# An expert's spare rows ahead of its main products, and gate and up weights loaded behind their own products

**Profile.** One profiled execution on the slowest core, in us unless ns is written; L12 is line 12 of the kernel. 1 busy time (PEld: TensorE's weight loads), 2 busy tenths in 40 slices (PEclk: granted clock), 3 DMA queues, 4 the chain that ended last, 5 costly groups with the idle time before them and its releaser, 6 DMA issues.

```text
span 620.0 us, 9326 instructions
## 1 busy us (share of the span) xinstructions
PE 526.2 (85%) x3626; PEld 392.5 (63%) x3627; DVE 251.0 (40%) x531; ACT 150.9 (24%) x285; POOL 66.9 (11%) x86
## 2 busy tenths in 40 slices
PE   4789958999989987999989897778889998788760
PEld 1789944998989987988675554444455555444310
DVE  2926937688663465414354121111021121111277
ACT  3444339785634422100110000000010010000010
POOL 4161720000000000010002500000010000000300
PEclk9999979999989999999969898998899999898775
DMA  8327891232328857495292599999999999999612
GB/s 221 104 83 214 225 306 43 74 132 84 121 68 285 258 158 249 144 397 219 91 414 78 191 357 394 386 408 410 402 394 390 386 406 418 414 423 423 235 45 85
DMA packets 55102, 157.11 MB, mean 253 GB/s; under 512 B 3542, under 2 KB 36018, under 8 KB 50964
## 3 DMA queue, kind: packets, MB, share of 16 engines
q1 hardware_dynamic: 46464, 135.11, 58.4%
q0 software_dynamic: 4784, 13.52, 7.3%
q10 hardware_dynamic: 3812, 7.88, 3.4%
HBM read 144.71 MB, written 11.78 MB: 252 GB/s over the span
## 4 chain that ended last, share of the span: by engine, by line
PE 71%; DMA 11%; DVE 8%; issue 5%; ACT 4%; SPq 1%; DVEq 0%; ACTq 0%
PE bank L1064 27%; PE bank L853 7%; PE bank L854 7%; PE bank L855 7%; PE bank L1007 7%; DMA expert_slots<-in_w_up 5%; DMA expert_slots<-in_w_branch_rnn 3%; PE bank L1057 2%; DMA expert_slots<-in_w_in 2%; PE bank L834 2%; PE bank L835 1%; PE bank L836 1%; PE bank L815 1%; PE bank L936 1%; DVE work L1472 1%
## 5 line engine op out<-in xcount | busy, mean ns | idle before, releaser
L1064 PE MATMUL bank<-expert_slots,work 128*64 128x256 f32 (+3 forms) x1584 | 192.6, 417 | 15.0 <-DMA expert_slots<-in_w_gate 5.0
L1064 PEld LDWEIGHTS bank<-expert_slots,work 128*64 128x64 f32 (+1 forms) x1584 | 106.1, 139 | 90.0 <-issue 47.2
L853 PE MATMUL bank<-z_high,weights_high 128*128 128x320 f32 (+1 forms) x320 | 100.4, 314 | 7.6 <-DVE weights_low L557 5.3
L855 PE MATMUL bank<-z_high,weights_low 128*128 128x320 f32 (+1 forms) x320 | 99.9, 312 | 0.0
L854 PE MATMUL bank<-z_low,weights_high 128*128 128x320 f32 (+1 forms) x256 | 80.2, 313 | 0.0
L557 DVE TENSOR_TENSOR weights_low<-expert_slots,weights_high 128x1024 fp32r<-128x1024 f32 (+1 forms) x54 | 60.3, 1142 | 40.4 <-ACT weights_high L551 40.1
L853 PEld LDWEIGHTS bank<-z_high,weights_high 128*128 128x128 f32 x320 | 60.8, 190 | 9.1 <-DVE weights_low L557 6.0
L551 ACT CAST weights_high<-expert_slots 128x1024 fp32r<-128x1024 f32 (+1 forms) x54 | 52.2, 987 | 47.1 <-DMA expert_slots<-in_w_in 18.1
L1839 DVE SCALAR_TENSOR_TENSOR work<-work,bank 128x256 f32<-128x256 f32 (+1 forms) x18 | 7.3, 406 | 134.5 <-ACT work L1377 128.6
L855 PEld LDWEIGHTS bank<-z_high,weights_low 128*128 128x128 f32 x320 | 60.8, 190 | 0.0
L854 PEld LDWEIGHTS bank<-z_low,weights_high 128*128 128x128 f32 x256 | 48.6, 190 | 0.0
(11 more groups left out here) (274 smaller groups left out, 611.2 us busy)
## 6 DMA issues: line engine op xcount, KB each, us to landing
expert_slots<-in_w_gate SPq DMA_DIRECT2D x16, 2048.0 KB, 13.9
expert_slots<-in_w_up SPq DMA_DIRECT2D x16, 2048.0 KB, 18.4
expert_slots<-in_w_down SPq DMA_DIRECT2D x15, 2048.0 KB, 17.3
expert_slots<-in_w_in SPq DMA_DIRECT2D x19, 1024.0 KB, 5.5
expert_slots<-in_w_branch_rnn SPq DMA_DIRECT2D x4, 1024.0 KB, 6.3
expert_slots<-in_w_out SPq DMA_DIRECT2D x4, 1024.0 KB, 5.0
expert_rows<-work ACTq DMA_DIRECT2D x30, 128.0 KB, 7.8
expert_rows<-work POOLq DMA_DIRECT2D x6, 384.0 KB, 10.3
```

The costliest lines, as they stand in the source:

```text
L853: nc.tensor.matmul(o, wh[:, k, :], xh, start=(k == 0), stop=False)
L855: mm = nc.tensor.matmul(o, wl[:, k, :], xh, start=False, stop=(k == kk - 1))
L1064: mm = nc.tensor.matmul(bank[m * j:m * j + m, cols], lhsT(k), rhs(k, j), start=(k == 0), stop=(k == kk - 1))
```

**Timings so far.**

| | before |
|---|---|
| median of 3 runs (lowest to highest) | 620.29 us (619.38 to 620.98) |
| profiled execution, span | 620.0 us |
| mean granted TensorE clock | 0.935 |
| TensorE matmul busy | 526.2 us (85%) |
| VectorE, ScalarE busy | 251.0 us, 150.9 us |
| HBM read, written | 144.71 MB, 11.78 MB |
| gate, up, down transfers | 2048 KB each; 13.9, 18.4, 17.3 us to landing |

**Reference program.**

```python
for e in range(N_EXPERTS):
    h = jax.nn.silu(xt @ w_gate[e]) * (xt @ w_up[e])
    y = y + combine[:, e:e + 1] * (h @ w_down[e]).astype(jnp.float32)
```

**Patch.** On TensorE, ScalarE and VectorE the spare rows of an expert come ahead of its main products, with the waits for rows and weights that they need there. The gate load of i now waits for the gate products of i - 3 (`hg_full`, new), the up load for its up products (`ha_full`). The control words that say which expert has spare rows are made ahead of `columns(0, 0)` instead of behind it.

```diff
+        hg_full = sem("hg_full")
...
-                    sp.wait_ge(hta_full, i - 2)
-                    load_hidden(i, s)
+                    sp.wait_ge(hg_full, i - 2)
+                    load_gate(i, s)
+                    sp.wait_ge(ha_full, i - 2)
+                    load_up(i, s)
                     sp.wait_ge(ya_full, i - 2)
                     load_down(i, s)
-            sp.wait_ge(hta_full, NE - 3)
-            load_hidden(LAST, 0)
+            sp.wait_ge(hg_full, NE - 3)
+            load_gate(LAST, 0)
+            sp.wait_ge(ha_full, NE - 3)
+            load_up(LAST, 0)
...
-                      lambda k, j: w_gate[s][:, k, 256 * j:256 * j + 256], KD, FIRST)
+                      lambda k, j: w_gate[s][:, k, 256 * j:256 * j + 256], KD, FIRST).then_inc(hg_full, 1)
...
-            def rest(s, n, b, last=False):
-
+            def rest(i, s, n, b, last=False):
+
+                if isinstance(i, int) and i == 0:
+                    pe.wait_ge(route_done, 1)
+                pe.wait_ge(xt_made, i + 1)
+                pe.wait_ge(g_in[s], 16 * (n + 1))
+                pe.wait_ge(u_in[s], 16 * (n + 1))
                 pe.wait_ge(yb_made, b + 1)
...
             def round_of(n, first):
                 for s in range(3):
                     i = 3 * n + s
+                    if first and s == 0:
+                        pe.wait_ge(ctrl_done, 1)
+                    maybe_rest(i, s, n)
                     hidden(i, s, n, ha_full)
                     if not (first and s == 0):
                         down(i - 1, (s - 1) % 3, n if s else n - 1)
                     turn(i + 1, (s + 1) % 3, n + (s + 1) // 3)
-                    if first and s == 0:
-                        pe.wait_ge(ctrl_done, 1)
-                    maybe_rest(i, s, n)
                     turn_hidden(ha_made, i + 1, hta_full)
...
             turn_own()
-            hidden(LAST, 0, NE // 3, la_full)
             has, b = rest_words(pe, LAST)
             with pe.If(has > 0):
-                rest(0, NE // 3, b + count, last=True)
+                rest(LAST, 0, NE // 3, b + count, last=True)
+            hidden(LAST, 0, NE // 3, la_full)
             turn_hidden(la_made, 1, lt_full)
...
             def round_of(n):
                 for s in range(3):
                     i = 3 * n + s
+                    maybe_rest(i)
                     silu_first(i + 1, s)
                     columns(i + 1, (s + 1) % 3)
-                    maybe_rest(i)
                     hidden_columns(i + 1)
```

More of the change, by code:

```diff
@@ L603, in unit, with of_expert, load_gate, load_up @@
                     sp.dma_start(wide, w_o[:, c:c + 256].rearrange("(k p) n -> p k n", p=P)).then_inc(done, 16)
[L605 to L609, removed]
+            def of_expert(name, e):
+                return t[name][0, e:e + 1] if isinstance(e, int) else t[name][0, bass.ds(e, 1)]
+            def load_gate(e, s):
+                sp.dma_start(w_gate[s], of_expert("w_gate", e).rearrange("o (p k) f -> p (o k) f", p=P)).then_inc(g_in[s], 16)
+            def load_up(e, s):
+                sp.dma_start(w_up[s], of_expert("w_up", e).rearrange("o (p k) f -> p (o k) f", p=P)).then_inc(u_in[s], 16)
             def load_down(e, s):
-                src = t["w_down"][0, e:e + 1] if isinstance(e, int) else t["w_down"][0, bass.ds(e, 1)]
-                sp.dma_start(w_down[s], src.rearrange("o (k p) f -> p (o k) f", p=P)).then_inc(d_in[s], 16)
+                sp.dma_start(w_down[s], of_expert("w_down", e).rearrange("o (k p) f -> p (o k) f", p=P)).then_inc(d_in[s], 16)
             def expert(e, s):
-                load_hidden(e, s)
+                load_gate(e, s)
+                load_up(e, s)
                 load_down(e, s)
@@ L1139, in maybe_rest @@
                 with pe.If(has > 0):
-                    rest(s, n, b)
+                    rest(i, s, n, b)
             def round_of(n, first):
@@ L1163, in _ @@
                     turn(v + NE, 1, v + NE // 3)
+                    rest(v + NE, 1, v + NE // 3, total + v)
                     hidden(v + NE, 1, v + NE // 3, ha_full)
-                    rest(1, v + NE // 3, total + v)
                     turn_hidden(ha_made, v + NE, hta_full)
@@ L1426, in _ @@
                 with act.Fori(0, count) as v:
+                    rest(v + NE, total + v)
                     gate_tanh(1, ha_full, v + NE, ha_tanh)
-                    rest(v + NE, total + v)
                     rows_out(v + LAST, 1, v + NE // 3, v + NE)
@@ L1432, in _ @@
             nc.scalar.copy(own_T, HB[2][:, 0:NTOK]).then_inc(own_turned, 1)
-            gate_tanh(0, la_full, 1, la_tanh)
             has, b = rest_words(act, LAST)
@@ L1436, in _ @@
                 rest(LAST, b + count)
+            gate_tanh(0, la_full, 1, la_tanh)
             act.wait_ge(y_out[2], 32 * (NE // 3))
@@ L1813, in columns @@
                 cp.then_inc(xt_made, 1)
[L1815 to L1820, removed]
             alone(tt(ov_cmp, bc(ov_end.unsqueeze(1), NOV, NE), bc(cst("iota_ov").unsqueeze(2), NOV, NE), ALU.is_le))
@@ L1833, in _ @@
             dve.wait_ge(ctrl_done, 1)
+            columns(0, 0)
+            step(V.tensor_copy(slot_i[:, :, :].rearrange("p k j -> p (k j)"), slot_f))
+            b = S.arrived(dve, "index")
+            V.tensor_copy(index_i[0:CAP, :], b[0:CAP, 0:NITEM]).then_inc(route_done, 1)
             def silu(n, th, out, gate, up, tanh, half, made):
@@ L1873, in _ @@
                     columns(v + NE, 1)
+                    rest(total + v)
                     silu_first(v + NE, 1)
-                    rest(total + v)
                     hidden_columns(v + NE)
@@ L1896, in add_gathered @@
                     alone(stt(rows[0:n, j, :], yg[j][k][0:n, :], weight[k][0:n, j:j + 1], rows[0:n, j, :], ALU.mult, ALU.add))
-            silu(1, th_a, hid_a, HB[0][:, 0:256], HB[0][:, 256:512], la_tanh, la_half, la_made)
             has, b = rest_words(dve, LAST)
@@ L1901, in _ @@
                 rest(b + count)
+            silu(1, th_a, hid_a, HB[0][:, 0:256], HB[0][:, 256:512], la_tanh, la_half, la_made)
             dve.wait_ge(lt_full, 1)
```

**After the run.** Slower: a run takes 0.99% more time than it did.

The changed kernel takes 625.57 us (median of 4 runs, 624.46 to 629.89) against 620.63 us before (4 runs): ratio 1.0099, 95% interval 1.0057 to 1.0140. It is slower by 4.9 us in the medians (0.8%), and by about 1% in the ratio. The ratios are estimated over fast runs alone, leaving out slow ones (two of the 31 runs of the kernel before, one of ten of the third experiment), and are not quotients of the medians.

What follows compares the result with a forecast made beforehand. The prediction took the weight stream to bound the kernel from the first expert on. A loss of 8 us from the hole, less 4 us for the old slow start, gave +4 us: 624.0 us, range 616.0 to 629.0 us.

Steps and rivals of the forecast that it cites:

- What bounds the stage: From the first expert on, the weight stream bounds the kernel, not TensorE; late in the stage 418 GB/s.
- The cause: Expert 1's spare rows, 7.8 us, delay down(0) to near 367.5 us; expert 3's down and expert 4's gate and up wait.
- The earlier start: Expert 3's gate transfer goes at about 341.6 us instead of 347.67, control words' loads costing some 1.5 us: 6 us gained.
- The size of the hole: After expert 3's gate and up, through at about 353 us: some 14 us empty against 6 us gained, loss of 8.
- the old stream began slowly: At the stage's start the old stream ran below the late rate, some 325 GB/s; that returns about 4 us.
- The rest of the path: From 367 us on each release brings a whole expert and the stream stays full; the tail stays as it was.
- The other side: Rival: earlier weights' lead is kept, other traffic fills the hole, waits shorten: 615 us; chance of faster 0.27.
- The tail: At the kernel's end: stays as it was, the last branch only changing sides of hidden(15).

Runs made afterwards that it cites:

- the third experiment: Kernel before with only expert 1's spare rows moved ahead of its main products, on all three engines: 626.89 us (10 runs), ratio 1.0105.

**Why the prediction was right, and where its sum was off.**

**What bounds the stage: right.** The weight transfers bound the experts, not TensorE. From 40 us into the stage the DMA engines are full for 180 us, at 402 GB/s before the change and 400 after, so a byte that is late at the start is late at the end. (The nines of the DMA line begin in the stage's third slice, not in its second as the prediction read them: its digits are 2, 5, 9.) The Trainium skill's "DMA: Bandwidth & Descriptors", Bandwidth, puts the ceiling of the SBUF ports at about 435 GB/s; the trace stays under it, with 400 to 402 GB/s over 180 us and 418 to 419 from 540 to 560 us.

**The cause: right, and shown.** The loss is a hole in the weight stream, made by expert 1's spare rows. Expert 1 is one of the two experts with spare rows. With those rows ahead of its main products, down(0), which follows these products, ends later. The down transfer of expert 3 needs the slot that down(0) frees, and gate and up of expert 4 stand behind it in SyncE's order. That transfer went out 29.8 us behind the stage's first product, before the change 23.3 us, and from 352 to 364 us the DMA engines were 14% busy; 40 us into the stage they had moved 1.76 MB less than before, worth 4.4 us at 400 GB/s. With only expert 1's spare rows moved ahead in the kernel before, it took 626.89 us (1.0105 times before, interval 1.0064 to 1.0145), as much as the whole change (625.57 us against 620.63 before it). With the whole change kept and only down(0) put ahead of those rows, it took 619.30 us (0.9977, interval 0.9942 to 1.0012).

**The earlier start: right in kind.** It was put at 6 us, with 1.5 us allowed for the control words' loads ahead of the first product. The first gate transfer (expert 3's) left 3.9 us behind the stage's first product in place of 11.3, so 7.4 us sooner, and the first product waited only 0.44 us (0.16 before the change). It did not save the time, as everything behind expert 3's up transfer was fixed by down(0). With the old release points and the new order the kernel took 623.74 us (1.0064, interval 1.0023 to 1.0104), no slower than with the new ones.

**The size of the hole: this step was mis-sized.** The sum was 14 us empty, less 6 us gained, less 4 us because the old stream began slowly: +4. The engines were empty for some 10 us (12 us at 14%), not 14. The step that missed is the time of expert 3's gate and up transfers: both were put through some 11 us after the first was issued, and they took 17.1 us, from gate's issue at 337.62 us to up's landing, 13.8 us behind its own issue at 340.91 us. The kernel before had shown nearly the same, 17.4 us (347.67 to 365.0 us). So the new stream began slowly too, and the 4 us were too much as well. Over the first 30 us, up to the late down transfer, the old stream moved 80, 267 and 329 GB/s in 10 us each, the new one 259, 317 and 20: (676 - 596) x 10 us is 0.80 MB, or 2.0 us at 400 GB/s, half of the forecast. The other half is a term that the sum lacked: in the 10 us behind the hole the new stream moved 315 GB/s, where the old one, 30 to 40 us into the stage, moved 410, which is another 0.95 MB, or 2.4 us. Two thirds of that come from the restart: in the 2 us behind the issue of the down transfer only 90 GB/s were moved. In the 8 us after that the engines were full (share 1.00) at 371 GB/s; why not at 410 is not shown. That is 4.4 us together. The total came out near the forecast by luck, as the two errors made up for each other.

**The rest of the path: nearly right.** The stream did stay full from there, with a share of 1.02. The tail was said to stay as it was. From the last wait for weights to the end it was 61.3 us before and 62.2 us after, with the last branch's wait (4.75 us) now ahead of hidden(15) and VectorE's 1.4 us behind that no longer covered; but these 0.9 us are not shown to be the branch's. With down(0) first, putting this branch back changed the median from 619.30 to 619.14 us, which is not told apart from nothing, and over six profiles the time from expert 14's first main product to the end was 64.6 to 66.6 us with the branch in its old place and 65.3 to 67.1 us in its new one.

**The other side: why it did not happen.** The prediction's strongest rival was that the lead of the earlier weights would be kept and TensorE's waits would shorten, for 615 us. TensorE did get ahead at first: expert 3's main products began 44.8 us behind expert 0's in place of 48.0. It then waited longer for gate and up weights, 20.8 us in all in place of 7.2. So TensorE's lead brought nothing while the transfers were full.

What stays open: 4.4 us are counted in bytes, where the medians differ by 4.9 and this pair of profiles by 6.2; why the stream behind the hole ran at 371 GB/s for 8 us; and whether the new release points cost up to 2 us of their own.

**What to carry to other kernels.**

Where a weight stream bounds a stage, ask of every reordering which slot comes free later, and what stands behind that transfer in the issuing engine's order: here some 8 us of work ahead of one product emptied the DMA engines while TensorE lost nothing. An earlier release of some transfers is worth little if a later one in the same order is held up. Count the bytes moved up to a fixed point of both traces: that gives 4.4 of the 4.9 us, with the slow restart in it, which the empty time alone leaves out. The point must lie behind every hole: with down(0) put ahead the engines had moved 2.0 MB more than in the kernel before after 40 us, but no more after 50 us, once a second, smaller hole had passed, and the time was that of the kernel before.

**What was not expected of the hardware.**

Before the change TensorE idled for 2.4 to 4.1 us at six experts between the turn of the next expert's rows and turn_hidden, where a skipped branch for the spare rows stands; the profile lists these waits as "issue". TensorE's waits from 330 us on, in the kernel before and then in the kernel after (engine, tile, line, what it waited for: us in total, times, longest):

```profile
PE bank L1089 <- issue: 21.0, 6, 4.1
PE bank L1064 <- DMA expert_slots<-in_w_gate: 5.0, 2, 3.2
...
PE bank L1064 <- DMA expert_slots<-in_w_up: 2.2, 2, 1.6
...
PE bank L1064 <- issue: 2.0, 1, 2.0
```

```profile
PE bank L1072 <- DMA expert_slots<-in_w_up: 14.8, 5, 9.3
PE bank L1072 <- issue: 10.3, 3, 4.8
...
PE bank L1072 <- DMA expert_slots<-in_w_gate: 6.0, 3, 2.3
PE bank L1117 <- issue: 4.3, 1, 4.3
```

With the branch ahead of the main products, 23.0 us of "issue" in 7 waits became 14.6 us in 4. The Trainium skill's "Runtime: NRT & Kernel Launch", Instruction fetch mechanics, says that a taken branch to a target outside the instructions at hand waits for a fetch by DMA. That would suit waits that come and go with the place of a branch, and each of the nine "issue" waits of 2.4 us and more in the two profiles from 330 us on holds one 16 KB packet of the DMA queue that the profile calls instruction, while the two shorter ones (2.0 and 1.3 us) hold none. Such packets also move where TensorE does not wait, so no run here shows what the time went into. The 8.4 us saved were taken up by waits for weights, which rose by 13.6 us.
